# Half-width updates in the chunk inverses, two reorderings in the mixer and memory stages, and ten products left out, in a two-layer hybrid encoder

## The edit

The updates of levels 1 to 4 compute and subtract only the columns that the level changes (every other group of 2^n columns), 32 of 64. Level 5 does the same with one contiguous half. The retention output moves to another tile, and VectorE's wait for the turning of that output, ahead of the first inverse, goes away with it. In the memory stage the first head's probabilities are turned ahead of the scores of heads 2 and 3, and ScalarE copies them out after head 0's exponentials (head 1's after head 2's). The ten products are left out in the odd pass of layer 0's loop.

```diff
-        ret_o = m4[:, 0:512]
-        ret_s = m4[:, 512:1024]
+        ret_o = front[:, 1024:1536]
+        ret_s = front[:, 1536:2048]
...
+        def half_columns(ap, n, odd):
+
+            if len(ap.shape) == 2:
+                return ap.rearrange("p (g two b) -> p g two b", two=2, b=1 << n)[:, :, odd, :]
+            return ap.rearrange("p u (g two b) -> p u g two b", two=2, b=1 << n)[:, :, :, odd, :]
...
+                def chunk_updates(d, lhsT, rhs, n, odd, name):
+
+                    b = fill("v")
+                    for k in range(8):
+                        u = 8 * d + k
+                        for h in halves_of:
+                            mm = pe.matmul(b[h, k * 32:(k + 1) * 32].rearrange("p (g b) -> p g b", b=1 << n), lhsT[h, u, :],
+                                           half_columns(rhs[h, u, :], n, odd), start=True, stop=True)
+                    end("v", mm, name)
...
-                            chunk_products("v", d, invT, prod, f"inv{d}")
-                        chunk_products("v", d, prod, invT, f"invT{d}")
+                            chunk_updates(d, invT, prod, n, d, f"inv{d}")
+                        chunk_updates(d, prod, invT, n, 1 - d, f"invT{d}")
...
+                turn_probs(1, (0,))
                 for h in (2, 3):
                     memory_scores(h)
...
-                turn_probs(1, (0, 1))
+                turn_probs(1, (1,))
...
-                        if c4 == 2:
+                        if c4 == 2 and not (l < DEPTH - 1 and odd and pairs is not None):
                             for k in range(10):
                                 pe.matmul(bank[5][:, 0:T], ident, xT[:, 0, :], start=True, stop=True)
...
-                v.wait_ge(*filled["yB"])
...
-                            o = m[:, 8 * d:8 * d + 8, :]
-                            taken(v.tensor_tensor(o, o, b[:, :].rearrange("p (u k) -> p u k", u=8), ALU.subtract))
+                            if n < LEVELS - 1:
+                                o = half_columns(m[:, 8 * d:8 * d + 8, :], n, d if m is inv else 1 - d)
+                                taken(v.tensor_tensor(o, o, b[:, 0:256].rearrange("p (u g b) -> p u g b", u=8, b=1 << n), ALU.subtract))
+                            else:
+                                at = 32 * (1 - d)
+                                o = m[:, 8 * d:8 * d + 8, at:at + 32]
+                                taken(v.tensor_tensor(o, o, b[:, 0:256].rearrange("p (u b) -> p u b", u=8), ALU.subtract))
...
+                    if h in (0, 2):
+                        turned_probs(h // 2)
...
-                turned_probs(0)
-                turned_probs(1)
                 attended(0)
```

More of the change, by code:

```diff
@@ L1680, in _, with turned_probs @@
                     taken(s.mul(memQ[:, 2 * h:2 * h + 2, :], b[:, :].rearrange("p (c t) -> p c t", c=2), 256 ** -0.5))
+                def turned_probs(h):
+                    b = take()
+                    taken(s.copy(probT[:, h].rearrange("p c q -> p (c q)"), b[:, :]))
                 for h in range(NH):
@@ L1691, in _ @@
                         taken(s.mul(memQ[:, 6:8, :], b[:, :].rearrange("p (c t) -> p c t", c=2), 256 ** -0.5))
-                def turned_probs(h):
-                    b = take()
-                    taken(s.copy(probT[:, h].rearrange("p c q -> p (c q)"), b[:, :]))
+                    if h in (0, 2):
+                        turned_probs(h // 2)
                 def attended(h):
```

## What the kernel has to compute

```python
lmat = jnp.where(strict, jnp.einsum('bhnid,bhnjd->bhnij', k_beta, k) * decay, 0.0)
rhs = jnp.concatenate([v * beta[..., None], k_beta * jnp.exp(gc)[..., None]], axis=-1)
sol = lax.linalg.triangular_solve(lmat + jnp.eye(c, dtype=F32), rhs, left_side=True, lower=True)

def memory_cross_attention(hq, m, w_q, w_k, w_v, w_o):
    ...
    scores = jnp.einsum('bshe,bmhe->bhsm', q, k).astype(F32) * (MEM_HEAD_DIM ** -0.5)
    p = jax.nn.softmax(scores, axis=-1).astype(v.dtype)
    o = jnp.einsum('bhsm,bmhe->bshe', p, v).reshape(b, s, D_MODEL)
    return o @ w_o

def expert_block(args):
    tok, wt, e = args
    xb = hf[tok]
    y = (jax.nn.silu(xb @ w_gate[e]) * (xb @ w_up[e])) @ w_down[e]
    return y * wt[:, None].astype(y.dtype)
```

## The kernel as it stood

| | |
|---|---|
| time, median of 3 | 1534.47 us (1533.87 to 1534.6) |
| the profiled execution: time, span | 1536.89 us, 1535.1 us |
| TensorE busy | 1286.2 us (84% of the span) |
| VectorE busy | 339.4 us (22%) |
| ScalarE busy | 223.9 us (15%) |
| GpSimd busy | 111.0 us (7%) |
| moved by DMA | 484.49 MB, mean 316 GB/s |
| mean granted TensorE clock | 0.931 |

### Profiler output for the unedited kernel

How to read it: one execution, slowest core, us unless ns; L and a number is a source line. 1 busy time by engine, 2 the same in 40 slices (tenths; PEclk the granted TensorE clock), 3 DMA queues, 4 the chain that set the end, 5 groups by cost and what they waited for, 6 DMA issues and landing times.

```text
span 1535.1 us, 22543 instructions
## 1 busy us (share of the span) xinstructions
PE 1286.2 (84%) x9904; PEld 824.6 (54%) x9904; DVE 339.4 (22%) x800; ACT 223.9 (15%) x465; POOL 111.0 (7%) x83
## 2 busy tenths in 40 slices
PE   8999999999759697787689998999986767757757
PEld 7477888884326353343247668788543423314314
DVE  1255730121010110101113367510311101001012
ACT  2312211211000010000011142321111001000012
POOL 1410301000200000000002013310000000000000
PEclk9999999999979898898889999999999889888888
DMA  9633028558999999999998330195799999999995
GB/s 365 252 110 111 4 96 349 210 222 356 421 421 421 416 417 422 416 422 420 422 398 340 109 111 4 48 413 199 309 420 421 421 422 421 422 422 422 422 422 208
DMA packets 90055, 484.49 MB, mean 316 GB/s; under 512 B 4465, under 2 KB 4977, under 8 KB 40945
## 3 DMA queue, kind: packets, MB, share of 16 engines
q1 hardware_dynamic: 89968, 483.21, 77.7%
HBM read 482.15 MB, written 1.05 MB: 315 GB/s over the span
## 4 chain that ended last, share of the span: by engine, by line
PE 49%; issue 30%; DMA 16%; DVE 2%; SPq 1%; ACT 1%; PEldq 1%; PEld 1%; POOL 0%; POOLq 0%; DVEq 0%; ACTq 0%
PE bank L405 14%; DMA ring<-in_w_up 12%; PE bank L414 5%; PE bank L693 4%; DMA ring<-in_w_down 4%; PE bank L966 3%; PE bank L488 2%; PE bank L443 2%; PE bank L937 2%; PE bank L939 2%; PE bank L455 2%; PE bank L914 2%; PE bank L1005 2%; PE bank L834 1%; PE bank L511 1%
## 5 line engine op out<-in xcount | busy, mean ns | idle before, releaser
L966 PE MATMUL bank<-ring,const 128*32 128x512 f32 x1920 | 288.9, 759 | 186.1 <-DMA ring<-in_w_up 124.7
L966 PEld LDWEIGHTS bank<-ring,const 128*32 128x32 f32 x1920 | 78.1, 135 | 378.0 <-issue 377.7
L405 PE MATMUL bank<-front,ring 128*128 128x256 f32 x704 | 155.2, 380 | 0.0
L405 PEld LDWEIGHTS bank<-front,ring 128*128 128x128 f32 x704 | 133.2, 190 | 18.6 <-issue 1.0
L1459 DVE TENSOR_TENSOR small<-small,bank 128x512 f32<-128x512 f32 x16 | 11.0, 688 | 461.9 <-PE bank L966 461.9
L1464 DVE TENSOR_TENSOR xT<-xT,bank 128x512 f32<-128x512 f32 x64 | 44.0, 688 | 237.9 <-PE bank L1019 237.9
L414 PE MATMUL bank<-ring,front 128*128 128x512 f32 x192 | 83.8, 595 | 0.0
L997 PE MATMUL bank<-xT,const 128*128 128x256 f32 x320 | 73.3, 384 | 0.0
L914 PEld LDWEIGHTS bank<-const,xn 128*128 128x128 f32 x576 | 66.0, 192 | 10.6 <-issue 10.5
L997 PEld LDWEIGHTS bank<-xT,const 128*128 128x128 f32 x320 | 59.5, 190 | 20.9 <-issue 13.4
L1005 PE MATMUL bank<-ring,const 128*32 128x512 f32 x512 | 58.2, 595 | 12.6 <-ACT dsm L1746 12.6
(11 more groups left out here) (353 smaller groups left out, 1482.2 us busy)
## 6 DMA issues: line engine op xcount, KB each, us to landing
ring<-in_w_gate SPq DMA_DIRECT2D x64, 2048.0 KB, 28.6
ring<-in_w_down SPq DMA_DIRECT2D x60, 2048.0 KB, 27.0
ring<-in_w_up SPq DMA_DIRECT2D x56, 2048.0 KB, 30.2
ring<-in_w_in SPq DMA_DIRECT2D x10, 2048.0 KB, 15.1
ring<-in_w_out SPq DMA_DIRECT2D x4, 2048.0 KB, 7.9
ring<-in_mem_w_q SPq DMA_DIRECT2D x4, 2048.0 KB, 8.1
ring<-in_mem_w_o SPq DMA_DIRECT2D x4, 2048.0 KB, 23.5
ring<-in_w_down SPq DMA_DIRECT2D x8, 1024.0 KB, 22.9
```

Of the source, the lines that this page charges most:

```text
L405: mm = pe.matmul(b[:, q * T:(q + 1) * T], w[:, ch, (f + q) * P:(f + q + 1) * P], rhsT[:, ch, :], start=ch == 0, stop=ch == DC - 1)
L966: mm = pe.matmul(bank[3 + part][e * SLOTS:(e + 1) * SLOTS, :], xg[:, ch, e * SLOTS:(e + 1) * SLOTS], w[e // 2][:, e % 2, q * DE:(q + 1) * ...
```

## Timing with the edit

The kernel now needs 0.8% less time.

The changed kernel takes 1523.17 us (median of 5 runs, 1520.34 to 1526.67), beside 1534.6 us for the kernel before (1533.87 to 1537.06): a ratio of 0.992, with a 95% interval of 0.9901 to 0.9939. That is 11.4 us less, inside the predicted range of 1509 to 1526 us but less than the 17 us forecast.

A forecast was written before the change was run, and what follows sets the result against it. The mixers and memory stage were taken to lie on the path, the experts' weight stream bounding the passes. 2 x (2.5 + 4 + 2) + 1.5 = 18.5 us, less 1.5, gave 17 us: 1517.5 us, range 1509 to 1526.

The forecast's parts named there:

- such savings pass to the end almost whole: Mixers and memory stage: time saved there should move the kernel's end almost whole, twice, once in each layer.
- The dropped wait, forecast at 2.5 us in each layer: Start of the inverses: VectorE's 3.57 us idle goes, first matrices and GpSimd's masks come sooner; 2.5 us of each layer's path.
- The levels, forecast at 4 us in each layer: Inverses' levels: 18 narrower blocks give 2.3 us, four subtractions fall from 2.84 to 1.7 us; together 4 us per layer.
- the block of narrow products at 0.80 us: Levels on TensorE: a block of 32 matmul instructions falls from about 0.93 to 0.80 us, its weight loads unchanged.
- The memory stage, forecast at 2 us in each layer: Between last scores and first weighted values, 2.9 us mostly waiting: turning head 0 early fills part, 2 us per layer.
- The ten products, forecast at 1.5 us: Ten products of 4.58 us: most becomes a wait for DMA of the down weights, landing near 797.5; gain 1.5 us.
- The 1.5 us taken off for the stream: Whole kernel: 1.5 us subtracted from the summed 18.5 us for what the weights' stream swallows.
- The other side: Strided columns slow moving reads and VectorE's subtractions, shorter TensorE work lowers the clock: about 1540 us; chance of slower 0.03.

## Looking back

### Why the prediction was right in its direction and range, and where its steps failed

**Main cause.** The kernel is 11.4 us faster (1534.6 to 1523.17 us, ratio 0.992, 95% interval 0.9901 to 0.9939) because three kinds of waiting left the stretches that TensorE bounds: 3.7 us in each layer's memory stage, idle time and the low clock behind it (75.7 to 72.0 us, and 48.1 to 44.4 us), about 2 us in the levels of each layer's inverses through shorter work of VectorE (26.6 to 24.4 us, and 26.5 to 24.6 us), and 2.7 us in layer 0's inverses through the dropped wait. Ahead of the levels of layer 1, 0.4 us were lost again, to a low clock that came in one of two traces of the kernel before and in both of the changed one. These stages together are 13.8 us shorter (means of two traces each), which the interval of the ratio (9.4 to 15.2 us) holds.

**That such savings pass to the end almost whole.** Nothing speaks against it, but the traces show it only within some us. The expert passes, with TensorE waiting for weights that arrive at about 421 GB/s before and after, took 988.1 and 989.5 us together before, and 986.8 and 991.5 us after. All the rest took 352.5 us twice before, and 351.4 and 352.2 us after. What the passes vary by is as large as the smaller terms, and the medians' 11.4 us lie below the stages' 13.8 us by less than that.

**The dropped wait, forecast at 2.5 us in each layer.** Right in layer 0: with the wait put back, and the ten products, which lie in another stage, the inverses took 32.54 us for 29.80, so it is worth 2.7 us. Wrong in layer 1: there they took 33.76 us with the wait and 33.9 to 34.3 without. The step that failed is "in each layer". It carried a row of layer 0 over to layer 1, where VectorE reaches this place at 914.5 us, later than TensorE's turning of the retention output at 913.3 to 913.9, so the wait was already over.

**The levels, forecast at 4 us in each layer.** Direction right, size half: 2.1 us. From the first update of level 1 to the turning of the query rows it was 26.5 to 26.7 us in both layers wherever VectorE subtracted all columns, and 24.4 to 24.6 us wherever it subtracted half. The term that failed is the block of narrow products at 0.80 us. It stayed at 0.93 us, and a kernel that multiplies all 64 columns on TensorE and subtracts only the changed half on VectorE took 1523.25 us, with layer 0's inverses at 29.83 us for 29.80. The weight loads fill the block: TensorE was busy loading weights in 2.00 of 2.00 us of the changed kernel (155 to 157 us), each half of the array gets 16 loads of 64 by 64 in 0.93 us, 58 ns each, and 32 columns instead of 64 do not shorten them. No run changed the loads themselves, so that they set the pace, and not another cost of each product, is argued. The Trainium skill, page "TensorE: Matmul & The Clock Gate", section "LDWEIGHTS (loading the stationary operand)", puts a load at its columns divided by 1.2, in ns, which gives an estimate of 53 ns for 64 columns. The trace agrees within 5 ns, with its 58 ns. Strided columns are no other explanation of the 0.93 us, since the last level reads 32 contiguous ones and its blocks take the same time (two in 1.84 us).

The 2.1 us came from VectorE. Its subtractions fell from 0.69 to 0.42 us. In the kernel before, eight row scalings took 3.85 us in a level while GpSimd's masks ran, and single ones, otherwise 0.28 us, lasted up to 1.38 us; with the full-width subtractions put back, one of 1.36 us stood beside a mask of 1.32 us. With half-width subtractions all eight were done in 1.71 us in the same place, and none took over 0.30 us, though a mask began while the last of them ran; there the mask took 1.66 us. The Trainium skill, page "SBUF — State Buffer", section "SBUF: two separate sides", has it that a VectorE instruction with two SBUF inputs and a GpSimd instruction that reads SBUF share one pair of ports under an exclusive lock, and that whichever starts second waits for the other's whole instruction. The trace agrees with its 1.36 us beside 1.32 us. The prediction had the shorter subtractions but not this, and how the 2.1 us divide between the two is not shown.

**The memory stage, forecast at 2 us in each layer.** Direction right, the term was too small: 3.7 us. The idle time ahead of the first weighted values shrank by about the 2 us counted. What was missed is that TensorE's clock fell there from 2.4 to 1.2 GHz: after 2.03 us of idle time the group took 3.45 us at a granted clock of 0.56, and 1.73 us at 1.00 once the gap was closed. The row was among those that the prediction used, 3.45 us for eight instructions, where the next eight of the same trace took 1.73 us. With the old order of the memory stage put back the stages were 3.72 us longer in layer 0 and 2.03 in layer 1, where the clock held; so 2.0 us are sure and the other 1.7 us hang on the clock.

**The ten products, forecast at 1.5 us.** Wrong: no gain can be told. That the last down weights land 20 us after the last up weights and turn the gap into a wait was right (3.03 us of waiting stood where 4.58 us of products had been). The failed step is that the rest would be gained. In three of five executions without the products the granted clock was 0.56 to 0.57 right behind that wait, and the last 16 products took 3.22 to 3.59 us instead of 1.92 us. The stretch took 23.1 to 23.5 us with the products and 22.3 to 24.1 without, both with a mean of 23.3 us.

**The sum.** Two terms too large (the wait by 2.3 us in all, the levels by 3.8 in all) and the products by 1.5 us stand against a term too small (the memory stage by 3.4 in all), which makes 18.5 into about 14 us. That the measured time still fell into the range is in part luck: what the memory stage gave beyond its term, through the clock, was in no step, and without these 3.4 us the 1523.2 us would have been about 1526.6, just outside. The 1.5 us taken off for the stream did not show as a loss in the passes, whose traces differ by more than that.

**The other side.** That strided columns would slow TensorE or VectorE did not come about: 0.93 us a block either way, 0.42 us a subtraction for 0.69. Nor did less work lower the mean granted clock: 0.931 in the profiled execution before, 0.928 to 0.933 in the five of the changed kernel.

### What to carry to other kernels

Halving the columns of a small product saves nothing where the weight load fills the time: look at the pace from start to start beside that of the loads before cutting columns, and measure the narrow work on each engine apart. Where TensorE is idle for 2 to 3 us ahead of full-rate work, compare the durations of equal groups after the gap and later ones. Such a gap cost 3.7 us for its 2.0 here, and leaving out ten products that nobody reads gained nothing, as the clock fell in the wait that took their place in three of five executions. A row of one layer doesn't hold for another layer whose engines arrive in another order.

### What the runs showed that was not expected

- Behind a gap of 2.03 to 2.04 us in the memory stage TensorE's granted clock was 0.56 in the kernel before, and with the old order put back 0.66 in layer 0 and 1.00 in layer 1 of one execution. Behind a gap of 3.0 us the same 16 down products took 1.92 us or up to 3.59 us.
- The gap of 2.12 us ahead of layer 1's first inverse products is still there in the changed kernel. In the 5 us behind it the granted clock was 0.66 or 0.67 in seven of eight traces and 1.00 in one, and the way from the pooling mixer's last products to the first update was 9.34 to 9.80 us in the seven and 8.96 us in the one.
- VectorE's scalings of 0.28 us stretched to as much as 1.38 us beside GpSimd's masks, while subtractions that read PSUM kept 0.42 and 0.69 us beside them. Where the scalings kept their 0.28 us, a mask beside them took 1.66 us.
- Four groups of small products at once run denser than two: 62 instructions of line 751 (64 by 64, on all four quarters of the array) took 1.02 us, 16 ns each, and those of a block, on two quarters, 29 ns each.
